# Eight one-token-block cores: decode requests dealt unevenly, and a second set of page buffers on one core

**Profiler page.** One profiled execution on the slowest core, in us unless ns is written; L12 is line 12 of the kernel. 1 busy time (PEld: TensorE's weight loads), 2 busy tenths in 40 slices (PEclk: granted clock), 3 DMA queues, 4 the chain that ended last, 5 costly groups with the idle time before them and its releaser, 6 DMA issues.

```text
span 857.7 us, 8365 instructions; the slowest of 8 cores (799.0 to 857.7 us)
## 1 busy us (share of the span) xinstructions
PE 691.7 (81%) x3327; PEld 284.9 (33%) x3327; DVE 218.6 (25%) x326; ACT 198.2 (23%) x328; POOL 77.4 (9%) x82
## 2 busy tenths in 40 slices
PE   4999899998989799996898776766767776766675
PEld 3555555555646466642231111111111111111110
DVE  5811542118556546315120000000000000000000
ACT  5511521135555644342121010110001010000000
POOL 5910000000321322000000000000000000000000
PEclk9999899999999999998999999999999999999999
DMA  8999888825777869979999999999999999999995
GB/s 288 331 326 308 301 247 271 283 77 186 252 213 231 260 252 390 315 261 328 333 327 339 329 340 329 335 331 335 334 330 332 331 332 333 337 332 335 330 343 214
DMA packets 71071, 257.29 MB, mean 300 GB/s; under 512 B 8249, under 2 KB 8377, under 8 KB 70896
## 3 DMA queue, kind: packets, MB, share of 16 engines
q1 hardware_dynamic: 66000, 239.19, 83.8%
q0 software_dynamic: 5024, 17.49, 6.5%
HBM read 255.52 MB, written 1.17 MB: 299 GB/s over the span
## 4 chain that ended last, share of the span: by engine, by line
DMA 52%; PE 36%; DVE 4%; ACT 2%; issue 2%; SPq 1%; POOL 1%; DVEq 0%; ACTq 0%; POOLq 0%
DMA few_raw<-weights 46%; PE ps L672 19%; PE ps L733 11%; DMA few_x_own<-x_own 2%; DMA few_x_raw<-xT 2%; PE ps L701 2%; DMA few_vc<-cache_v,few_index_v 1%; PE ps L877 1%; PE ps L804 1%; PE ps L818 1%; PE ps L834 1%; PE ps L772 1%; SPq L642 1%; ACT few_w_hi L950 0%; PE ps L850 0%
## 5 line engine op out<-in xcount | busy, mean ns | idle before, releaser
L733 PE MATMUL ps<-few_raw,few_h_x 128*64 128x512 f32 x704 | 191.1, 631 | 74.3 <-DMA few_raw<-weights 73.7
L672 PE MATMUL ps<-few_w_hi,few_xb_hi 128*128 128x512 f32 x274 | 118.4, 432 | 15.1 <-DVE few_w_lo L1252 15.1
L733 PE MATMUL ps<-few_raw,few_act_x 128*64 128x512 f32 x352 | 94.9, 618 | 40.9 <-DMA few_raw<-weights 40.7
L733 PEld LDWEIGHTS ps<-few_raw,few_h_x 128*64 128x64 f32 x704 | 37.1, 137 | 219.9 <-DMA few_raw<-weights 211.8
L672 PE MATMUL ps<-few_w_hi,few_xb_lo 128*128 128x512 f32 x274 | 109.6, 400 | 0.0
L672 PE MATMUL ps<-few_w_lo,few_xb_hi 128*128 128x512 f32 x274 | 109.3, 399 | 0.0
L733 PE MATMUL ps<-few_raw,few_xq 128*64 128x512 f32 x320 | 75.0, 605 | 1.9 <-POOL few_xq L1595 1.9
L1252 DVE TENSOR_TENSOR few_w_lo<-few_raw,few_w_hi 128x1024 fp32r<-128x1024 f32 x41 | 52.7, 1286 | 76.7 <-ACT few_w_hi L950 76.7
L672 PEld LDWEIGHTS ps<-few_w_hi,few_xb_hi 128*128 128x128 f32 x274 | 52.0, 190 | 48.8 <-issue 21.4
L950 ACT CAST few_w_hi<-few_raw 128x1024 fp32r<-128x1024 f32 x41 | 42.7, 1042 | 65.1 <-DMA few_raw<-weights 32.8
L733 PEld LDWEIGHTS ps<-few_raw,few_act_x 128*64 128x64 f32 x352 | 17.4, 134 | 117.7 <-DMA few_raw<-weights 117.7
(11 more groups left out here) (175 smaller groups left out, 515.3 us busy)
## 6 DMA issues: line engine op xcount, KB each, us to landing
few_raw<-weights SPq DMA_DIRECT2D x444, 512.0 KB, 18.4
few_x_raw<-xT SPq DMA_DIRECT2D x8, 516.0 KB, 12.4
few_psc<-pool_scale SPq DMA_DIRECT2D x1, 512.0 KB, 8.2
few_x_own<-x_own SPq DMA_DIRECT2D x1, 512.0 KB, 20.9
y<-few_y SPq DMA_DIRECT2D x4, 128.0 KB, 12.4
few_const<-const SPq DMA_DIRECT2D x1, 462.5 KB, 9.4
few_kc<-cache_k,few_index_k POOLq DMA_INDIRECT x16, 7.3
few_vc<-cache_v,few_index_v POOLq DMA_INDIRECT x16, 8.3
```

What stands on the lines that cost most here:

```text
L672: mm = nc.tensor.matmul(out, x, w[:, k, :], start=start and i == 0, stop=stop and i == 2)
L733: mm = nc.tensor.matmul(bank(i)[k * s.ROWS:(k + 1) * s.ROWS, :], operand(i)[:, at, 0:s.ROWS], raw(n)[:, k, :], start=j == 0, stop=kt >= BL ...
```

**Timings so far.**

| what | number |
|---|---|
| measured, median of 3 | 858.65 us |
| profiled execution: its own time, its span (slowest core, 1) | 859.61 us, 857.7 us |
| four-tile cores 1, 3, 5: span | 857.7, 852.8, 851.6 us |
| core 0 (92 prompt tokens, one tile): span | 844.7 us |
| three-tile cores 6, 7: span | 827.1, 831.8 us |
| two-tile cores 2, 4: span | 801.8, 799.0 us |
| core 1: chain that ended last | DMA 52%, PE 36% |
| core 1: moved | 257.29 MB, mean 300 GB/s |
| core 0: DMA share in 200:240, 240:280, 280:320, 320:360 us | 0.57, 0.74, 0.50, 0.76 |
| core 0, 200:420 us: the gather of keys and of values waiting for TensorE; TensorE waiting for values and for keys | 70.4 and 22.8; 16.9 and 11.0 us |
| core 2, 200:420 us: TensorE busy with scores (112 matmuls) and with values of cached pages (128 matmuls) | 8.3 and 10.5 us |

**Computes.**

```python
def reference(...):                        # xp: 512 prompt tokens; xs: 8 requests x 4 tokens
    q, k, v, u, ga, gb = in_proj(xp, ...)  # RMSNorm, x @ w_in (2048 x 8192), norm of q and k per head
    o_attn = stick_breaking_blocked(q, k, v, sb_bias[l])
    u_ext = jnp.concatenate([zeros, u], axis=1)          # 15 rows of history
    o_pool = pool_branch(u_ext, pos_p, w_pool[l], pool_scale[l])   # trailing means over 2, 4, 8, 16
    xp = merge_and_ffn(xp, o_attn, o_pool, ga, gb, ...)
    q, k, v, u, ga, gb = in_proj(xs, ...)
    k_all = jnp.concatenate([cache_k[l][page_table].reshape(b_s, past_len, N_HEADS, HEAD_DIM), k], axis=1)
    v_all = jnp.concatenate([cache_v[l][page_table].reshape(b_s, past_len, N_HEADS, HEAD_DIM), v], axis=1)
    o_attn = stick_breaking(q, k_all, v_all, sb_bias[l], pos_s, k_pos_s)
    ...                                                  # pooling and merge as for the prompt

def stick_breaking(q, k, v, sb_bias, q_pos, k_pos):
    z = jnp.einsum('bthd,bshd->bhts', q, k) * (HEAD_DIM ** -0.5) + sb_bias[None, :, None, None]
    causal = k_pos[None, :] < q_pos[:, None]
    log_keep = jnp.where(causal, jax.nn.log_sigmoid(-z), 0.0)
    after = lax.cumsum(log_keep, axis=3, reverse=True) - log_keep
    a = jnp.exp(jnp.where(causal, jax.nn.log_sigmoid(z) + after, -jnp.inf))
    return jnp.einsum('bhts,bshd->bthd', a, v)

def merge_and_ffn(x, o_attn, o_pool, g_attn, g_pool, ...):
    mixed = jax.nn.sigmoid(g_attn) * (o_attn @ w_attn_proj) + jax.nn.sigmoid(g_pool) * o_pool
    h = x + mixed @ w_out
    gate, up = jnp.split(rms_norm(h, norm2_g) @ w_gate_up, 2, axis=-1)
    return h + (jax.nn.silu(gate) * up) @ w_down
```

**Modification.** Requests are no longer one to a core. The order of programs over the prompt is `DEAL`; two-tile cores get two requests, four-tile cores none. Own prompt tokens: 92 on core 0, 56 on cores 2 and 4, 60 on cores 1, 6 and 7 (three tiles), 64 on cores 3 and 5 (four tiles), so that there are still 96 or 64 rows on each. A core with two requests has a second set of page buffers (`kc_b`, `vc_b`) and of score buffers in the region of the input x, whose tensors are cut from 516 to 264 columns there; its ring has one base landing buffer less, and the requests take turns unit by unit. Four-tile cores have landing buffers in place of the pages. Core 0 holds two pairs of key pages and two of value pages, in place of some landing buffers. Both pages of a gather now count up one semaphore.

```diff
-FEW = 64 - NT
-MANY = TOKENS - (CORES - 1) * FEW
-FEW_ROLES = {tiles: Role(f"few{tiles}", FEW, tiles * P, True, 3.5, 1, 6, 2, 5, 3) for tiles in (4, 3, 2)}
-ROLES = [*FEW_ROLES.values(), Role("many", MANY, P, False, 4.5, 1, 5, 4, 3, 3)]
+FEW = 64
+DEAL = ["many", "few2", "few2", "few3", "few3", "few3", "few4", "few4"]
+REQ = {"few4": 0, "few3": 1, "few2": 2, "many": 1}
+MANY = TOKENS - sum(FEW - NT * REQ[name] for name in DEAL[1:])
+few = lambda tiles, every: Role(f"few{tiles}", FEW - NT * REQ[f"few{tiles}"], tiles * P, REQ[f"few{tiles}"], True, every, 1, 6 - (tiles == 2), 2, 5, 3)
+ROLES = [few(4, 5), few(3, 3.5), few(2, 2.25), Role("many", MANY, P, REQ["many"], False, 4.5, 2, 5, 4, 3, 3)]
...
-PART_OF = [0, 7, 1, 6, 2, 5, 3, 4]
+PART_OF = [0, 3, 1, 6, 2, 7, 4, 5]
...
-        prompt, sample = [(PROMPT, i) for i in range(s.P_UNITS)], [(NEW, 0)] + [(CACHE, g) for g in range(GROUPS)]
+        s.CACHES = requests * GROUPS
+        prompt = [(PROMPT, i) for i in range(s.P_UNITS)]
...
+        s.AT_ORDER = [(NEW, q) for q in range(requests)] + [
+            u for i in range(s.CACHES) for u in prompt[ceil(i * share):ceil((i + 1) * share)] + [(CACHE, i)]]
+        if not requests:
+            s.AT_ORDER = prompt
...
-                "early": [(-1, K_END)] * IN_PAGES + [(KV_LAST[0], K_END)] * IN_V + [(-1, s.GP_IN_FROM - 1)],
+                "early": [(-1, K_END if s.REQ else always)] * (IN_PAGES - 1) + [(-1, K_END)] + [(KV_LAST[0], K_END)] * IN_V + [(-1, s.GP_IN_FROM - 1)],
...
-                "x": [(X_FREE[j], (s.X_OWN_FROM if j < 2 else s.H_FROM) - 1) for j in range(4)] + [(n, always) for n in X_FREE],
-                "pages": [(pages_used[0], always)] * 2 + [(pages_used[1], always)] * 2 + [(turned(PROMPT, s.P_UNITS - 1), always)],
+                "x": ([(x_free(0, j), (s.X_OWN_FROM if j < 2 else s.H_FROM) - 1) for j in range(4)]
+                      + [(max(x_free(1, j), pages_used[1], samples_turned) if s.REQ > 1 else x_free(1, j), always) for j in range(4)]),
+                "pages": ([(pages_used[0], always)] * 2 + [(pages_used[1], always)] * 2 if s.REQ else []) + [(turned(PROMPT, s.P_UNITS - 1), always)],
...
-                "early": ([(-1, s.PSC_FROM - 1)] * 2 + [(-1, LAST[B_POOL] - 2)] * 2 + [(-1, KV_LAST[-1])] * 2
-                          + [(-1, LAST[B_OUT] - 1)] * 2 + [(-1, PLACE_OF[TURN_S] - 1)]),
+                "early": [(-1, KV_LAST[-1])] * 2 + [(-1, LAST[B_OUT] - 1)] * 2 + [(-1, PLACE_OF[TURN_S] - 1)] * 2,
...
+        if s.REQ > 1:
+            x_parts += [("kc_b", [P, s.HELD * GP, AW], F32), ("vc_b", [P, s.HELD * GP, AW], F32)] + [
+                (f"{name}1", [P, GP * PAGE], F32) for name in ("z_s", "sum_s", "wT_s")]
...
-                for part in range(s.HELD):
-                    gather("cache_k", mem.index_k, mem.kc, part, k_page)
-                for part in range(s.HELD):
-                    gather("cache_v", mem.index_v, mem.vc, part, v_page)
+                AHEAD = s.HELD * s.REQ
...
+                for part in range(AHEAD):
+                    gather("cache_k", mem.index_k, True, part, k_page)
+                for part in range(AHEAD):
+                    gather("cache_v", mem.index_v, False, part, v_page)
...
-                        if kind == CACHE and part + s.HELD < GROUPS:
+                        if kind == CACHE and part + AHEAD < s.CACHES:
                             pool.wait_ge(scored, u + 1)
-                            gather("cache_k", mem.index_k, mem.kc, part + s.HELD, k_page)
+                            gather("cache_k", mem.index_k, True, part + AHEAD, k_page)
```

More of the change, by code:

```diff
@@ L139, with __init__ @@
 IN_PAGES, IN_V = 5, 4
-X_FREE = [STREAM.index((KV, KV_BLOCKS - 1, j)) for j in range(4)]
+X_PLACE = 4 * KC * (TOKENS + NT)
 class Role:
-    def __init__(s, name, own, seq, halves, every, held, raw, parts, ahead, ahead_v):
-        s.name, s.OWN, s.SEQ = name, own, seq
+    def __init__(s, name, own, seq, requests, halves, every, held, raw, parts, ahead, ahead_v):
+        s.name, s.OWN, s.SEQ, s.REQ = name, own, seq, requests
+        s.NS = requests * NT
         s.HALVES = halves
         s.HELD, s.RAW, s.PARTS, s.AHEAD, s.AHEAD_V = held, raw, parts, ahead, ahead_v
-        s.ROWS = s.OWN + NT
+        s.ROWS = s.OWN + s.NS
+        s.XS = 3 * S_TILE + s.NS
         s.URO = s.ROWS + HIST
         s.NB = s.SEQ // P
-        s.TOK = s.SEQ + NT
+        s.TOK = s.SEQ + s.NS
         s.SPACE = TOKENS if halves else s.SEQ
-        s.U_HALO, s.U_SAMPLE, s.U_STATE = s.OWN, s.OWN + HIST, s.OWN + HIST + NT
-        s.UW = s.U_STATE + HIST
+        s.X_WIDTH = s.SPACE + NT if requests < 2 else s.TOK
+        s.U_HALO = s.OWN
+        s.U_SAMPLE = [s.OWN + HIST + q * (NT + HIST) for q in range(requests)]
+        s.UW = s.OWN + HIST + requests * (NT + HIST)
         s.C_COUNT = C_ROLE
@@ L169, in __init__ @@
         s.C_WIDTH = s.C_MASK + s.SEQ
-        s.KEYS_S, s.QUERIES = s.NB, s.NB + 1
-        s.HALF_UNITS = s.NB + 2
+        s.KEYS_S, s.QUERIES = s.NB if requests else None, s.NB + bool(requests)
+        s.HALF_UNITS = s.QUERIES + 1
         s.UNITS = 2 * s.HALF_UNITS
@@ L183, in __init__ @@
         s.P_UNITS = PAIRS if s.HALVES else PAIRS // 2
-        prompt, sample = [(PROMPT, i) for i in range(s.P_UNITS)], [(NEW, 0)] + [(CACHE, g) for g in range(GROUPS)]
-        share = len(prompt) / GROUPS
-        s.AT_ORDER = sample[:1] + [u for i, one in enumerate(sample[1:])
-                                   for u in prompt[ceil(i * share):ceil((i + 1) * share)] + [one]]
+        s.CACHES = requests * GROUPS
+        prompt = [(PROMPT, i) for i in range(s.P_UNITS)]
+        share = len(prompt) / max(s.CACHES, 1)
+        s.AT_ORDER = [(NEW, q) for q in range(requests)] + [
+            u for i in range(s.CACHES) for u in prompt[ceil(i * share):ceil((i + 1) * share)] + [(CACHE, i)]]
+        if not requests:
+            s.AT_ORDER = prompt
         s.AT_UNITS = len(s.AT_ORDER)
@@ L193, in __init__ @@
         s.APPLY_CACHE = [min([m + 1 for m in s.SCORE_AFTER if m + 1 >= s.SCORE_AFTER[s.AT[CACHE, g]] + APPLY]
-                             + [s.SCORE_AFTER[s.AT[CACHE, g]] + APPLY + 1]) for g in range(GROUPS)]
+                             + [s.SCORE_AFTER[s.AT[CACHE, g]] + APPLY + 1]) for g in range(s.CACHES)]
+        s.APPLIED_LAST = s.APPLY_CACHE[-1] if requests else 0
         s.HALF_PARTS = s.P_UNITS // 2
         s.APPLY_HALF = [max(APPLY_HALF[0], s.SCORE_AFTER[s.AT[PROMPT, s.HALF_PARTS - 1]] + APPLY), APPLY_HALF[1]]
-        assert s.APPLY_CACHE[-1] < END[KV_LAST[3]] and s.APPLY_HALF[0] < END[KV_LAST[3]] and GATE_AT < FIRST[B_ATTN]
+        assert s.APPLIED_LAST < END[KV_LAST[3]] and s.APPLY_HALF[0] < END[KV_LAST[3]] and GATE_AT < FIRST[B_ATTN]
         s.AT_FREE = PLACE_OF[TURN_S] + 1
@@ L337, in constants @@
     c[:, C_HEAD:C_HEAD + 4] = (r % 32 // NT)[:, None] == np.arange(4)
-    c[:, C_NEW:C_NEW + NT] = np.where(np.arange(NT) > r[:, None] % NT, 0.0, MASKED)
+    for q in range(s.REQ):
+        key = np.arange(s.NS)
+        c[:, C_NEW + q * s.NS:C_NEW + (q + 1) * s.NS] = np.where((key // NT == q) & (key % NT > r[:, None] % NT), 0.0, MASKED)
     token = prompt_order(core)
@@ L394, in __init__ @@
                  ("sum_p", [P, COL], F32)]
+        of_request = lambda name, *rest: [(f"{name}{q}", *rest) for q in range(s.REQ)]
         self.raw = run(0, *landing(s.RAW))
-        beside_keys, in_values = (landing(IN_PAGES), landing(IN_V)) if s.HALVES else ((), ())
+        no_pages = landing(IN_PAGES - 1) if not s.REQ else []
+        beside_keys, in_values = (landing(1 if no_pages else IN_PAGES), landing(IN_V)) if s.HALVES else ((), ())
         pad = lambda name, size: (f"under_{name}", [P, size // 4], F32)
@@ L401, in __init__ @@
         if s.HALVES:
-            at_pages, in_pages, after_at = region(pages, beside_keys, landing(IN_PAGES))
+            if s.REQ:
+                at_pages, in_pages, after_at = region(pages, beside_keys, landing(IN_PAGES))
+            else:
+                (no_pages,) = region(no_pages)
+                at_pages, in_pages, after_at = region(pages[2:], beside_keys, landing(1))
+                at_pages, in_pages = [None, None] + at_pages, no_pages + in_pages
         (self.const, self.par, self.ms, self.root, self.rstd, self.pages, self.pages_f, self.index_f,
@@ L464, in __init__ @@
                  pad("act", 8 * two_tiles - 4 * FT * s.ROWS), ("y", [s.ROWS, D], F32)])
-            self.xb_hi, self.xb_lo = x_parts
+            self.xb_hi, self.xb_lo, *more = x_parts
+            if more:
+                self.kc_b, self.vc_b = more[0:2]
+                self.samples.append(more[2:])
             self.ga, self.gp, self.psc, self.mp = x_late[8], x_late[9], x_late[19], x_late[20]
@@ L472, in __init__ @@
         else:
[L473 to L477, removed]
+            at_pages, (self.x_own, self.h, self.psc, self.mp), (_, self.act_x, self.y), early = region(
+                pages + [("hold", [P, s.P_UNITS, COL], F32)] + gates,
```

(73 more changed lines are left out.)

293 lines of the change are left out of this document (164 added, 129 removed).

**Forecast.** It took the volume a core loads by DMA as the main bound, with two-tile cores last: 801.8 + 50 - 15 + 4, about 841 us, plus one for the launch, 842 us, 8 times in 10 between 829 and 857 us.

**Effect.** Change in run time: -1.1%.

The kernel took 850.67 us (median of 4 runs, 847.12 to 852.55) against 859.85 us for the kernel before in the same comparison (857.91 to 883.19): a ratio of 0.9888, 95% interval 0.9851 to 0.9925, or 1.1% faster, which is within 2%. The profiled execution took 847.12 us, its span is 845.3 us.

The account below looks back on a forecast made before the run.

Parts of the forecast that it names:

- What sets a core's end is mostly the volume that it loads: All cores: the bytes loaded mostly set the end, as core 2 runs at DMA share 1.00 and 335 GB/s from 400 us.
- a request is some 50 us of DMA: Moved requests: about 17 MB of pages each, at 335 GB/s some 50 us, lost by four-tile and gained by two-tile cores.
- Some 20 us of TensorE for a request: Four-tile cores: losing their request also takes some 20 us of TensorE work off them.
- 15 of the 50 us are absorbed where the DMA share is 0.78 and 0.84: Two-tile cores, where attention begins: part of the added page loading falls into DMA time not full, worth about 15 us.
- The lost landing buffer and the doubled gathers cost 4 us: Two-tile cores: one landing buffer less and twice the gathers, which wait for TensorE, add 4 us to the sum.
- Four-tile cores end at 805 to 815 us: Four-tile cores: without their request's DMA and TensorE work they end near 805 to 815 us, from up to 857.7.
- Core 0 ends at about 825 us through a second pair of pages: Core 0, gathers waiting for used pages between 200 and 360 us: two pairs give back 15 to 25 us of 844.7.
- The slowest of the two-tile cores at 841 us, and one us for the launch: Two-tile cores set the new end: 801.8 + 50 - 15 + 4, about 841 us, plus one for the launch, 842 us.
- Three-tile cores unchanged, up to 831.8 us: Three-tile cores: their end does not move with the change and stays at up to 831.8 us.

**Why the prediction was right, and where it was not.**

The prediction said 842 us (829 to 857): the four-tile cores fall well below the others, the two-tile cores become last, and the gain is small. 850.67 us was measured, and each group of cores ended about where it was put, the two-tile cores a little later. But the mechanism by which it got there was wrong in its main step, and that the sizes still fit was in part luck.

The main cause of the measured 1.1% is that the end moved from a four-tile core with one request (857.7 us) to a two-tile core with two (845.3 us), and that a request costs 41 to 46 us wherever it is put. Most of that cost is the engines' work in the attention stage and not the loading of its pages. With 14.7 MB of page loads left out and all work kept, the two-tile cores of the new kernel reached pooling 3 and 14 us earlier and ended 4 and 15 us earlier (one run), and the four-tile cores of the old kernel ended 0.4 to 5 us earlier. With all cached products of the two-tile cores made twice at the same volume, core 2 reached pooling 15 us later. With one request's share of both work and pages taken off the two-tile cores, pooling came 44 us earlier and they ended 36 and 39 us earlier.

Point by point:

- *"What sets a core's end is mostly the volume that it loads", and a request is some 50 us of DMA.* This is the step that failed. The DMA share of 1.00 was read from 400 to 600 us, and the request isn't served there but between 190 and 350 us. In that stage of core 2 before, TensorE waited for no weights and for pages only 14.4 us, and the queue that issues the weights waited for TensorE to free a landing buffer in 154 of 200 us. With the second request's later pages left out of the new kernel, core 2 spent 31 us less of DMA time in that stretch and was only 2.9 us shorter in it: nearly all of that time became idle. The price came out close, at 41 and 46 us, by luck: the work of a request happens to take about as long as its bytes.
- *Some 20 us of TensorE for a request.* Right for the products with pages, and too small as a whole. On core 2 the stretch from 160 us to the first pooling product grew from 159.8 to 200.8 us. TensorE's busy time in it grew from 130.1 to 160.0 us: 18.3 us are products with pages (19.9 to 38.2 us), 3.4 us transposes, and 8 us aren't split here. The granted clock (mean 0.93 before, 0.89 after) is about 2 us of them, as the same program on another chip, at 0.93, had TensorE busy for 158.2 us and was no faster. Its idle time grew by 11 us: waits for VectorE and ScalarE by 7, time in which it waited for nothing that the profile shows by 12, while waits for pages fell by 8. The prediction had no term for that idle time. On the four-tile core 3 TensorE's busy time from 160 us to pooling fell by 47 us (209.8 to 162.6), not 20: 18.4 us are products with pages, and 11.7 us are the products of the request's four new tokens with the key and value weights, which go away whole there. On a two-tile core a second request hardly adds to these (9.8 to 11.1 us).
- *15 of the 50 us are absorbed where the DMA share is 0.78 and 0.84.* Those shares stayed at 0.73 and 0.83. Idle DMA time before 440 us, summed over stretches of 20 us as length times one minus the share, was 36.2 us before and 34.4 after on core 2. The stage grew longer as the pages came, so nothing was absorbed.
- *The lost landing buffer and the doubled gathers cost 4 us.* Neither was measured by itself. With both requests attending to half of their pages and the memory plan kept, the two-tile cores ended at 807.9 and 812.3 us, 8 and 11 us behind those of the kernel before on that chip, so all that is left (the buffer, the spacing, the second request's new tokens, the late `pool_scale`) costs more than 4 us. The prediction didn't have the last of these: VectorE waits 17 and 18 us for it on cores 2 and 4, where it had waited for none. What that costs at the end is open.
- *Four-tile cores end at 805 to 815 us.* 805.8 to 814.1 us in the four runs of the comparison, but by work: core 3 reached pooling at 331.8 us in place of 387.2, with the 47 us less of TensorE, while the DMA share of that stretch was 0.72 before and 0.65 after. Loading 14.7 MB less in the old kernel had moved such cores by 5 us at most. What the landing buffers in place of the pages gave them wasn't measured.
- *Core 0 ends at about 825 us through a second pair of pages.* 826.8 us in the profiled run. Of its gather of keys waiting for TensorE, 70.4 us between 200 and 420 us, 32.7 are left, and of TensorE's 27.9 us of waits for keys and values none. With the old core 0 program put back under the new deal it ended at 846.9 to 851.8 us on another chip, never last; whether this part is worth a few us of the kernel's time is open.
- *The slowest of the two-tile cores at 841 us, and one us for the launch.* They ended at 842.7 to 848.9 us in the undisturbed runs of the comparison; that is most of the 9 us by which the time lies above the forecast. The sum named one end for two cores, and the time is that of the later one. The launch was nearer to 2 us (847.12 - 845.3).
- *Three-tile cores unchanged, up to 831.8 us.* They ended at 822.8 to 833.3 us in the undisturbed runs.

The Trainium skill, page Perfetto Trace Analysis, section Optimization Strategy, says that a kernel can have several regimes with a different most-contended engine in each. By that rule the trace of core 2 agrees: TensorE and the engines that it works with until about 360 us, the DMA after about 440 us (share 1.00 at 333 GB/s, TensorE busy 114 of 160 us and waiting for weights). The busy shares alone don't show the first of these, as the DMA share is 0.89 there; the runs with pages left out do.

**What to carry to other kernels.**

Before a change in volume is priced by the DMA rate, look in the stage where the bytes move at what their consumer waits for, and leave the bytes out with the work kept. Two signs mislead. That the issuing queue waits for a buffer doesn't tell which of the two leads: in the new kernel it did so for 167 of 200 us in the attention stage and for 141 of 260 us in the DMA-bound part. And a high DMA share isn't a price: on core 2, between 240 and 360 us, it fell from 0.98 to 0.77 with the second request's later pages left out, and pooling came 2.9 us earlier. Moving work between cores gains only the distance to the next core in line: here over 40 us came off the old last cores and the kernel kept 9 of them.

**What the runs showed of the hardware.**

Products of 128x32 with 256 columns, each to its own 32 rows of the result, overlap: 128 of them with cached keys have a mean of 403 ns, together 51.6 us, and keep TensorE busy for only 9.1 us. The Trainium skill, page TensorE: Matmul & The Clock Gate, section The mechanism (of packing small matmuls), says that tiles of the array at different positions can work at the same time; the trace agrees in that they overlap. Made twice, the four groups of such products of core 2 had 62.8 us of busy time in place of 36.0: here the second pass over a page cost less than the first.

A freed 14.7 MB on each of three cores did not make the others clearly faster: in the one run that compares core 0 ended at 847.0 us (844.6 to 856.5 without), core 4 at 807.8 us (806.5 to 814.3), and only core 2 came out below its range, at 800.2 us (805.7 to 813.8).
